# A two-layer decoder trunk with a mixture of experts on one core: fixing the experts of the second turn, and moving the first turn's phases by one place in the ring

### Which function is being tuned?

```python
def hier_moe(h, wg, bg, wr, br, w_gate, w_up, w_down):
    glog = ht @ wg + bg                              # 4 groups
    g_sel = argmax(glog)
    elog = (ht @ wr + br).reshape(t, 4, 8)[g_sel]    # 8 experts of that group
    top_v, top_i = lax.top_k(elog, 2)
    gate_w = softmax(top_v) * p_g
    eid = g_sel * 8 + top_i
    ...
    hid = silu(xb @ w_gate[e]) * (xb @ w_up[e])      # 1024 -> 512
    y = (hid @ w_down[e]) * row_gate                 # 512 -> 1024

for i in range(2):
    x = x + g1 * mixer_i(modulate(rmsnorm(x), sh1, sc1))
    x = x + g2 * hier_moe(modulate(rmsnorm(x), sh2, sc2))
```

### Which lines change?

The second turn becomes fixed as well: it holds the first blocks of experts 4 to 7. A flag for each of the four (`has`) is written by VectorE as soon as the counts are known; SyncE waits for it, and not for `route_ready`, and loads a lane if its expert has tokens. The second turn makes no lane copies and TensorE waits for its transfers directly. The rest of these experts' tokens goes into the table's turns, as for experts 0 to 3, and the first table turn is the third. Up to 17 turns are possible instead of 16. The first turn's phases 0, 1, 2 lie in the ring's places 2, 0, 1 instead of 0, 1, 2, so that its phase 5 (place 2) waits for phase 0 and no longer for phase 2, and the second turn's phases 0, 1, 2 wait for `used` 1, 2 and 5 instead of 0, 1 and 5. The preloads of the phases are issued in an order that fits. The table's arithmetic has one more operation in each use of `shift` and three writes more around the end (one of them before the table).

```diff
-MAXP = 16
+MAXP = 17
-FIRST = NSUB
+FIRST = 2 * NSUB
+        def slot(i, ph):
+            return (ph + RING - 1) % RING if isinstance(i, int) and i == 0 and ph < RING else ph % RING
         def piece(l, i, ph, at):
             ...
-            return wbuf[:, bass.ds(at + ph % RING * NSUB * PIECE, PIECE)]
+            return wbuf[:, bass.ds(at + slot(i, ph) * NSUB * PIECE, PIECE)]
+        def fixed_turn(i):
+            return isinstance(i, int) and i < 2
 # SyncE
                 for ph in range(RING + ASIDE[l], PHASES):
-                    sp.wait_ge(m.used[ph - RING], 1)
+                    sp.wait_ge(m.used[(ph + 1) % RING], 1)
                     guess(l, ph)
-                sp.wait_ge(route_ready, l + 1)
...
-                passes = sp.value_load(tab[0:1, 0:1], min_val=MINP, max_val=MAXP)
-                now = entries(0, 1, NE - 1), entries(5, 1, 1)
+                sp.wait_ge(m.tables, 1)
+                flags = [sp.value_load(has[0:1, j:j + 1], min_val=0, max_val=1) for j in range(NSUB)]
                 for ph in range(PHASES):
                     if ph < RING:
-                        sp.wait_ge(m.used[ph if ph < ASIDE[l] else ph + RING], 1)
+                        sp.wait_ge(m.used[(1, 2, 5)[ph]], 1)
                     else:
                         sp.wait_ge(m.used[ph - RING], 2)
-                    into(ph, now)
+                    for j in range(NSUB):
+                        sp.dma_start(ring(ph, j), experts_src(l)[ph // 2][(NSUB + j) * P:(NSUB + j + 1) * P,
+                                                                         (ph % 2) * PIECE:(ph % 2 + 1) * PIECE],
+                                     cond=(flags[j] > 0)).then_inc(m.landed[ph], 16)
                     if (l, ph) == (0, RING - 1):
                         ada_load(7)
+                sp.wait_ge(route_ready, l + 1)
+                passes = sp.value_load(tab[0:1, 0:1], min_val=MINP, max_val=MAXP)
 # the preloads of SyncE, layer 0 (layer 1 likewise)
-            guess(0, 1)
+            guess(0, 2)
...
-            guess(0, 0)
+            guess(0, 1)
...
-            guess(0, 2)
+            guess(0, 0)
 # VectorE, route
+                v.tensor_scalar(has[0:1, :], count[0:1, NSUB:2 * NSUB], 1.0, None, ALU.is_ge).then_inc(m.tables, 1)
...
-                def shift(q4, up, down, n):
+                def shift(turn4, q4, up, down, n):
+                    link(v.tensor_scalar(q4, turn4, float(NSUB), 0.0, ALU.subtract, ALU.max))
...
-                v.tensor_copy(valid[:, :], ps[:, 3, 3 * NB:4 * NB]).then_inc(route_ready, 1)
+                link(v.tensor_scalar(tab[0:1, TAB + 2 * NB + NSUB:TAB + 2 * NB + FIRST], dense[0:1, 1, NSUB:FIRST],
+                                     float(DC), None, ALU.mult))
+                link(v.tensor_copy(valid[:, :], ps[:, 3, 3 * NB:4 * NB]))
+                v.tensor_copy(valid[:, NSUB:FIRST], count[:, NSUB:FIRST]).then_inc(route_ready, 1)
 # VectorE, turns
-                        own = own_places(1)
-                        copy_lanes(1, 0, own)
-                        copy_lanes(1, 1, own)
                         dve.wait_ge(m.tables_mm, 2)
 # ScalarE, end of the first turn
-                        act.wait_ge(route_ready, l + 1)
-                        own = own_place(1)
-                        copy_lane(1, 0, own)
 # TensorE
-                        if first:
+                        if fixed_turn(i):
                             loaded(pe, l, i, ph)
                         else:
-                            pe.wait_ge(m.lane1, (i - 1) * PHASES + ph + 1)
-                            pe.wait_ge(m.lane23, ((i - 1) * PHASES + ph + 1) * 2)
+                            pe.wait_ge(m.lane1, (i - 2) * PHASES + ph + 1)
+                            pe.wait_ge(m.lane23, ((i - 2) * PHASES + ph + 1) * 2)
```

More of the change, by code:

```diff
@@ L179, in trunk @@
         tab = sb("tab", [1, TAB + COLS * NB], I32)
+        has = sb("has", [1, NSUB], I32)
         valid = sb("valid", [P, NB])
-        slotof = sb("slotof", [P, 2, MAXP])
+        slotof = V[:, 2252:2252 + 2 * MAXP].rearrange("p (i n) -> p i n", i=2)
         gslot = sb("gslot", [P, 2, TT])
@@ L360, in guess @@
                 for j in range(NSUB):
-                    sp.dma_start(ring(ph, j), experts_src(l)[ph // 2][j * P:(j + 1) * P,
+                    sp.dma_start(piece(l, 0, ph, j * PIECE), experts_src(l)[ph // 2][j * P:(j + 1) * P,
                                                                      (ph % 2) * PIECE:(ph % 2 + 1) * PIECE]
@@ L476, in _ @@
             sp.wait_ge(ux_mm, DC // 2)
+            guess(1, 2)
+            sp.wait_ge(ada_used, 2 * 11 + 2)
             guess(1, 1)
-            sp.wait_ge(ada_used, 2 * 11 + 2)
-            guess(1, 0)
             sp.wait_ge(gate_mm, HEADS)
@@ L485, in _ @@
             sp.wait_ge(o_mm, DC)
-            guess(1, 2)
+            guess(1, 0)
             sp.wait_ge(ht_mm, 2)
@@ L703, in copy_lane, with turn @@
                     a.activation(piece(l, i, ph, PIECE), piece(l, i, ph, own), ACT.Copy).then_inc(m.lane1, 1)
-                def turn(i, own=None):
+                def turn(i):
                     first = isinstance(i, int) and i == 0
                     second = isinstance(i, int) and i == 1
-                    if not first and not second:
+                    if not fixed_turn(i):
                         own = own_place(i)
@@ L714, in turn @@
                     for ph in range(4):
-                        if not first and not (second and ph == 0):
+                        if not fixed_turn(i):
                             repeat(ph)
@@ L725, in turn @@
                             sorted_tokens(0, b)
-                    if not first:
+                    if not fixed_turn(i):
                         repeat(4)
@@ L740, in turn @@
                             sorted_tokens(1, b)
-                        return own
-                own = turn(0)
+                turn(0)
+                turn(1)
+                act.wait_ge(route_ready, l + 1)
                 passes = act.value_load(tab[0:1, 0:1], min_val=MINP, max_val=MAXP)
-                turn(1, own)
                 with act.Fori(2, passes) as i:
@@ L1118, in route @@
                 link(v.tensor_tensor(upper_holes, filled, twos, ALU.subtract))
-                link(v.tensor_scalar(base, four, 7.0, None, ALU.add))
-                link(v.tensor_scalar(low, upper_holes, -float(NSUB), 6.0, ALU.mult, ALU.add))
+                link(v.tensor_scalar(base, four, FIRST + 3.0, None, ALU.add))
+                link(v.tensor_scalar(low, upper_holes, -float(NSUB), FIRST + 2.0, ALU.mult, ALU.add))
                 link(v.tensor_tensor(low, low, three, ALU.add))
@@ L1136, in route @@
                 link(v.tensor_tensor(k1, third, u, ALU.add))
-                link(v.tensor_scalar(spread4[:, 1, 0:3, :], spread4[:, 1, 0:3, :], float(NSUB), None, ALU.add))
+                link(v.tensor_scalar(spread4[:, 1, 0:3, :], spread4[:, 1, 0:3, :], float(FIRST), None, ALU.add))
                 link(v.tensor_tensor(classes[:, :, :], classes[:, :, :], excl, ALU.mult))
@@ L1173, in route @@
                 link(v.scalar_tensor_tensor(out=single4, in0=holes, scalar=float(NSUB), in1=multi4, op0=ALU.mult, op1=ALU.subtract))
-                link(v.tensor_scalar(holes, holes, 1.0, None, ALU.add))
+                link(v.tensor_scalar(holes, holes, 2.0, None, ALU.add))
                 link(v.tensor_scalar(both4, multi4, 2.0, float(NSUB), ALU.mult, ALU.add))
-                def shift(q4, up, down, n):
+                def shift(turn4, q4, up, down, n):
+                    link(v.tensor_scalar(q4, turn4, float(NSUB), 0.0, ALU.subtract, ALU.max))
                     link(v.tensor_scalar(up, q4, multi4[0:n, :], None, ALU.is_le))
@@ L1184, in route @@
                 up, down = slotsum[0:NB, 0:1], slotsum[0:NB, 7:8]
-                shift(turn0, up, down, NB)
+                shift(turn0, slotsum[0:NB, 2:3], up, down, NB)
                 link(v.tensor_tensor(up, up, b, ALU.add))
@@ L1259, in experts @@
                 link(v.tensor_scalar(gturn[:, :, :], gturn[:, :, :], float(NSUB), None, ALU.mult))
-                shift(gturn[:, :, :], up, down, P)
+                shift(gturn[:, :, :], r1[:, 14:16, :], up, down, P)
                 link(v.tensor_tensor(gturn[:, :, :], gturn[:, :, :], up, ALU.add))
@@ L1283, in copy_lanes, with turn @@
                     v.tensor_copy(piece(l, i, ph, 2 * PIECE), piece(l, i, ph, own[0])).then_inc(m.lane23, 1)
-                    dve.wait_ge(m.lane23, ((i - 1) * PHASES + ph) * 2 + 1)
+                    dve.wait_ge(m.lane23, ((i - 2) * PHASES + ph) * 2 + 1)
                     dve.nop(nofuse=True)
                     v.tensor_copy(piece(l, i, ph, 3 * PIECE), piece(l, i, ph, own[1])).then_inc(m.lane23, 1)
-                def turn(i, own=None):
+                def turn(i):
                     lk = Link(dve, m.link, i * EXPERT_LINKS + n0)
@@ L1296, in repeat @@
                         copy_lanes(i, ph, own)
```

(27 more changed lines are left out.)

### What did one profiled run look like?

How to read it: one execution, slowest core, us unless ns; L and a number is a source line. 1 busy time by engine, 2 the same in 40 slices (tenths; PEclk the granted TensorE clock), 3 DMA queues, 4 the chain that set the end, 5 groups by cost and what they waited for, 6 DMA issues and landing times.

```text
span 1305.3 us, 17729 instructions
## 1 busy us (share of the span) xinstructions
PE 997.9 (76%) x6356; PEld 549.1 (42%) x6356; DVE 613.1 (47%) x1035; ACT 363.7 (28%) x405; POOL 59.4 (5%) x85
## 2 busy tenths in 40 slices
PE   6999899667767766786779978988575666757766
PEld 4786786523312221231237867844231212213324
DVE  2684767344434423444442697563243334244443
ACT  2203322313222212332223251323232222223232
POOL 0000200000000000000000650020000000000000
PEclk8899979978877877878989998898798878878989
DMA  9949966998997999989999987667989999999992
GB/s 349 304 171 379 363 258 243 422 417 337 422 422 306 396 422 420 396 331 404 422 417 398 409 323 300 258 271 325 423 327 420 422 403 422 422 422 422 422 422 87
DMA packets 88437, 473.12 MB, mean 362 GB/s; under 512 B 11560, under 2 KB 22344, under 8 KB 41544
## 3 DMA queue, kind: packets, MB, share of 16 engines
q1 hardware_dynamic: 87800, 472.29, 89.6%
q10 hardware_dynamic: 592, 0.23, 0.1%
HBM read 565.82 MB, written 1.05 MB: 434 GB/s over the span
## 4 chain that ended last, share of the span: by engine, by line
DMA 38%; PE 36%; DVE 14%; SPq 5%; issue 3%; ACT 2%; DVEq 1%; ACTq 0%
DMA wbuf<-in_moe_w_up 15%; DMA wbuf<-in_moe_w_down 15%; PE ps L1667 11%; PE ps L1707 7%; PE ps L1486 4%; DVE wbuf L1283 3%; DVE wbuf L1286 3%; DMA wbuf<-in_moe_w_gate 3%; SPq L433 3%; PE ps L1499 2%; DMA adabuf<-in_ada_w 2%; PE ps L1647 2%; SPq L471 2%; DMA wbuf<-in_ada_w 1%; DVE side L865 1%
## 5 line engine op out<-in xcount | busy, mean ns | idle before, releaser
L1667 PE MATMUL ps<-wbuf,rowsum 128*32 128x512 f32 x2368 | 350.1, 751 | 208.1 <-DVE wbuf L1286 192.0
L703 ACT ACTIVATE wbuf<-wbuf 128x2048 f32 x102 | 194.7, 1912 | 456.6 <-DMA wbuf<-in_moe_w_up 215.9
L1667 PEld LDWEIGHTS ps<-wbuf,rowsum 128*32 128x32 f32 x2368 | 95.0, 152 | 459.0 <-DVE wbuf L1286 224.7
L1283 DVE COPY wbuf<-wbuf 128x2048 f32 x102 | 125.1, 1226 | 342.6 <-DMA wbuf<-in_moe_w_up 182.3
L1707 PE MATMUL ps<-wbuf,V 128*32 128x512 f32 x1152 | 145.0, 652 | 44.2 <-DVE wbuf L1286 44.2
L1286 DVE COPY wbuf<-wbuf 128x2048 f32 x102 | 125.2, 1227 | 15.0 <-DVE wbuf L1283 9.8
L1707 PEld LDWEIGHTS ps<-wbuf,V 128*32 128x32 f32 x1152 | 37.1, 118 | 141.4 <-issue 85.4
L1647 PE MATMUL ps<-sg,V 128*128 128x256 f32 x304 | 73.4, 385 | 2.7 <-DVE V L1328 2.7
L1647 PEld LDWEIGHTS ps<-sg,V 128*128 128x128 f32 x304 | 55.2, 191 | 25.7 <-issue 15.0
L1486 PE MATMUL ps<-side,wbuf 128*128 128x256 f32 x256 | 57.4, 388 | 0.8 <-ACT side L621 0.8
L1486 PEld LDWEIGHTS ps<-side,wbuf 128*128 128x128 f32 x256 | 49.9, 195 | 8.1 <-issue 1.0
(11 more groups left out here) (344 smaller groups left out, 1007.4 us busy)
## 6 DMA issues: line engine op xcount, KB each, us to landing
wbuf<-in_moe_w_gate SPq DMA_DIRECT2D x152, 1024.0 KB
wbuf<-in_moe_w_up SPq DMA_DIRECT2D x144, 1024.0 KB
wbuf<-in_moe_w_down SPq DMA_DIRECT2D x144, 1024.0 KB
adabuf<-in_ada_w SPq DMA_DIRECT2D x18, 2048.0 KB, 13.2
wbuf<-in_ada_w SPq DMA_DIRECT2D x3, 4096.0 KB, 19.0
wbuf<-in_cm_w SPq DMA_DIRECT2D x8, 1024.0 KB, 12.5
side<-in_moe_w_up SPq DMA_DIRECT2D x8, 1024.0 KB, 8.6
adabuf<-in_moe_w_down SPq DMA_DIRECT2D x8, 1024.0 KB, 9.5
```

The lines of the kernel that those rows point to most:

```text
L703: a.activation(piece(l, i, ph, PIECE), piece(l, i, ph, own), ACT.Copy).then_inc(m.lane1, 1)
L1283: v.tensor_copy(piece(l, i, ph, 2 * PIECE), piece(l, i, ph, own[0])).then_inc(m.lane23, 1)
L1667: last = mm(ps[SLOTS * j:SLOTS * (j + 1), bank, :], xg[:, SLOTS * j:SLOTS * (j + 1), 4 * h + k], piece(l, i, ph, j * PIECE)[:, k * F:(k + ...
```

### How long did it take before?

| | before |
|---|---|
| time, median of three | 1305.42 us |
| profiled execution: its own time / span | 1307.04 / 1305.3 us |
| PE busy | 997.9 us (76%) |
| VectorE busy / ScalarE busy | 613.1 us (47%) / 363.7 us (28%) |
| moved by the main DMA queue | 472.29 MB, mean of all 362 GB/s |
| chain of waits: DMA / PE / DVE | 38% / 36% / 14% |
| turns of both layers (multiplications of `hid`, L1306) | 19 |
| lane copies by ScalarE (L703) | 102, 1912 ns each |
| lane copies by VectorE (L1283 and L1286) | 102 each, 1226 and 1227 ns each |

### Faster or slower?

Run time went up by 2.2%.

| | before | after |
|---|---|---|
| time, median (four runs each) | 1305.24 us | 1333.2 us (1327.28 to 1338.5) |
| ratio after / before | | 1.0216, 95% interval 1.0169 to 1.0263 |
| profiled execution: its own time / span | 1307.04 / 1305.3 us | 1336.59 / 1334.9 us |
| turns of both layers | 19 | 20 |
| bytes of the main DMA queue | 472.29 MB | 472.29 MB |

The page of the changed kernel first: busy time and share of each engine, the transfer rate in 40 slices, the main queue, and two groups of instructions (line, engine, operation, count, then busy time and mean ns of one, then the idle time before them).

The account below looks back on a forecast made before the run. The prediction took the kernel behind the router as bound by transfers at 422 GB/s. Gains of 5 us (layer 0) and 3.5 us (layer 1), less 0.5 us for table arithmetic, made 8 us, so 1297 us, range 1290 to 1324 us.

Parts of the forecast that it names:

- an empty expert "may cost a turn more": Fixed lanes of experts 4 to 7: an expert without tokens leaves a lane unused and may cost a turn; no price.
- a second load of an expert with over 32 tokens: Experts 4 to 7: 6.3 MB or 15 us more; one gives about 1310 us, two 1322; none only a little likelier.
- "holes": Transfer gaps left by turns with shared loads: they would take up some of the second loads' time; no size given.
- The earlier start of the second turn: Handover from first turn: without two lane copies, second turn starts 3 to 5 us sooner; 5 (layer 0), 3.5 (layer 1) summed.
- the longer table arithmetic: Table computation before the table's turns: costs under 1 us, entered in the sum as 0.5 us.
- Issuing the loads earlier: Handover: phase 5 about 8 us sooner, second turn's first two phases land some 10 us sooner; not all kept.
- Behind the router the stage is held by transfers: Expert stage: transfers run at 422 GB/s in most of it, and the chain goes through the landing of weights.
- The other removed copies lay under transfers: Removed lane copies other than the two before the second turn's start: hidden under transfers, with no term in the sum.

### Why was the prediction wrong?

**The main cause.** The prediction said 1297 us, a gain of 8 us. The kernel takes 1333.2 us, 28 us more, because an expert whose lane is now fixed has no tokens. Expert 5 is empty in layer 1 and its lane runs idle. Before, the 32 blocks behind the first turn filled eight turns exactly; with four more in fixed lanes 28 would be left, seven turns, but only three are there, so 29 are left and need eight. So layer 1 needs ten turns instead of nine and 472.4 us instead of 444.3 us. With other counts in those lanes (the first and last group of eight experts exchanged in layer 1, no empty lane) the changed kernel took 1303.8 us beside 1306.1 us before, a ratio of 1.0003 (0.9985 to 1.0021), with 19 turns. With one lane too many in layer 1 and nothing else changed, the old kernel took 1322.79 us, a ratio of 1.0147 (1.0115 to 1.018), with 20 turns and not a byte more. Both ways round the time follows the number of turns.

**The step that failed: an empty expert "may cost a turn more".** The prediction named this in one clause, with no price, and left it out of its sum and of its range, whose end of 1324 us came from second loads. It deserved more weight: by bytes there were 61 loads for 64 experts, so at least three experts were not loaded at all, being empty; the first turn's eight, four in each layer, are always loaded. If the three fall anywhere among the other 56, the chance that at least one is among the eight concerned (experts 4 to 7 of both layers) is 0.38, an estimate from these counts. The reference's counts show 74 blocks in the 76 lanes of 19 turns, and layer 1 with 36 blocks in 36 lanes, none to spare.

A turn more isn't free though no byte is added. This is one turn of the changed kernel in the stretch with the hole, between the `hid` multiplications at 1131.09 and 1166.24 us (length, busy times of PE, PEld, DVE, ACT and POOL, granted clock, DMA share, GB/s):

```profile
1131.00:1166.00 35.00, 29.20 (x216) 11.48 (x216) 18.43 (x20) 13.31 (x10) 0.00 (x0) 0.90 0.64 230
```

It shares loads, so few bytes are asked for. TensorE is busy for 29.2 of 35 us, and the chain of waits from 1128 to 1170 us is 72% TensorE, 12% lane copies and 10% transfers, while the transfers run at 230 GB/s: 16 us of the 35 without any. The same bytes spread over more turns leave more such gaps. In layer 1 the time without transfers rose from 36.9 to 64.8 us. The old kernel with one lane too many puts the price of a turn at 17 to 20 us. Another 7 us stand in the second turn's stretch, with 18 transfers instead of 24; that part is read from the profile and no run shows it alone.

**The rival that was priced, a second load of an expert with over 32 tokens, did not occur.** The queue moved 472.29 MB both times, and experts 4 to 7 have at most 12 tokens. Its working was loose too. 15 us on 1297 us give 1312 us, and twice that 1327 us, where the prediction had 1310 and 1322 us, with the rest left to "holes" without a figure. And with one expert in eight over the limit, of eight experts none has a chance of 0.34 and exactly one 0.39, so that no second load was not the likelier of the two.

**The earlier start of the second turn, "3 to 5 us", was 0.5 to 1.3 us.** The prediction said that the turn's start hangs on two lane copies that stand ahead of the tokens' layout. So it was in the old kernel, but TensorE's work before it moved as well. These rows of the old kernel's timeline (start, us, engine, line, operation) show TensorE's small product L1716 and VectorE's copy of it, L1314, which stands behind the lane copies; layer 0, then layer 1:

```profile
251.83 0.97 PE L1716 MATMUL ps<-V,sg 128*128 128x32 f32 x8
256.93 0.18 DVE L1314 COPY slotof<-ps 128x32 f32<-128x32 f32 x1
```

```profile
895.47 0.97 PE L1716 MATMUL ps<-V,sg 128*128 128x32 f32 x8
896.17 1.23 DVE L1286 COPY wbuf<-wbuf 128x2048 f32 x1 [0.21 <-DVE wbuf L1283]
897.31 0.18 DVE L1314 COPY slotof<-ps 128x32 f32<-128x32 f32 x1
```

In layer 0 the product ends at 252.80 us and the lane copies hold up its use by 4.1 us, as forecast; in layer 1 it ends at 896.44 us, and they hold it up by 0.9 us only. The same two instructions in the changed kernel, where `slotof` lies in `V`:

```profile
255.48 0.97 PE L1728 MATMUL ps<-V,sg 128*128 128x34 f32 x8
```

```profile
896.93 0.98 PE L1728 MATMUL ps<-V,sg 128*128 128x34 f32 x8
```

```profile
897.95 0.19 DVE L1325 COPY V<-ps 128x34 f32<-128x34 f32 x1 [8.03 <-PE ps L1728]
```

VectorE now sits idle for 8.03 us and is released by TensorE: the start hangs on TensorE. Counted from the layer's first gather, the product ends 3.0 us later than before in layer 0 (55.28 instead of 52.27 us) and 0.3 us later in layer 1. That leaves about 1.1 and 0.6 us. As measured, the second turn began 60.2 us after the first gather instead of 61.5 us in layer 0, and 60.4 instead of 60.9 us in layer 1.

Two things took the 3.0 us. One is the longer table arithmetic: from the first gather to the `hid` product went 33.8 us instead of 33.0 us in layer 1 and as much more in layer 0, 0.9 us later in each, where the sum took 0.5 us for both, and now ahead of everything that follows. The other is TensorE's first half of the down product, 2.0 us longer in layer 0 on a lower granted clock. Rows of TensorE's timeline, before and then after:

```profile
236.97 3.64 PE L1707 MATMUL ps<-adabuf,V 128*32 128x512 f32 x32 [0.69 <-ACT V L729]
```

```profile
238.57 5.66 PE L1719 MATMUL ps<-adabuf,V 128*32 128x512 f32 x32 [0.69 <-ACT V L741]
```

The granted clock was 1.00 over 236 to 241 us before and 0.66 over 238 to 245 us after: 1.00 is the level of 2.4 GHz, and 0.66 a mean between this and 1.2 GHz. It was no single event. In layer 0 these 32 matmuls took 3.64 us in all three profiles with the old code there and 5.66, 5.71 and 5.56 us in all three with the changed code. TensorE had waited 1.20 to 1.24 us for VectorE ahead of `hid`'s transposition in the first three and 1.99 to 2.01 us in the others. In layer 1 the changed code took 5.88, 5.31 and 5.66 us, and the old code 6.41, 3.64 and 6.46 us at nearly equal waits of 1.43, 1.47 and 1.42 us. So the wait alone doesn't decide it, and what does stays open. It bears on the lane copies too. In the old kernel with the two groups exchanged, where the 32 matmuls took 3.64 us in layer 1, the copies held up the small product's use by 3.7 us there (its end at 895.24 us, L1320 at 898.98 us), and not by 0.9 us. So 3 to 5 us stood behind the copies where TensorE ran at full clock, and the step that failed is that TensorE's own time before them was taken as unchanged.

**Issuing the loads earlier did what was said and was worth nothing that can be measured.** In layer 0 phase 5 was issued at 214.33 us instead of 220.56 and the second turn at 219.73 instead of 229.36. But the second turn's third phase waits for the first turn's end and its fourth for the turn's own start, as the prediction said. From the layer's first gather the first turn's end came 3.0 us later in layer 0 and 0.3 us later in layer 1, and the second turn's start only 1.3 and 0.5 us sooner. The hole only changed place. These are the issues of transfers in layer 1, old kernel and then changed:

```profile
869.44 5.50 SPq L433 DMA_DIRECT2D wbuf<-in_moe_w_gate  x8
887.75 22.64 SPq L433 DMA_DIRECT2D wbuf<-in_moe_w_up  x8
```

```profile
859.76 4.35 SPq L456 DMA_DIRECT2D wbuf<-in_moe_w_gate  x8
889.22 21.37 SPq L456 DMA_DIRECT2D wbuf<-in_moe_w_up  x8
```

The gate weights are asked for 9.7 us sooner, the up weights 1.5 us later, in a layer that began 1.1 us later. With no lane empty the trade is seen in the rates of layer 1: the changed kernel moved 366 GB/s over 842 to 882 us, where the old one had 299, and 236 GB/s over 882 to 912 us, where the old one had 316. With the changed kernel's second turn waiting for the table again (and no empty lane) the ratio to the kernel before was 0.9996 (0.9975 to 1.0017), against 1.0003 with the early loads: the same within the noise.

**What was right.** Behind the router the stage is held by transfers: 422 GB/s in long stretches. The Trainium skill, "DMA: Bandwidth & Descriptors", section "Bandwidth", has 425 GB/s for one core streaming 16 MB with the pair's other core idle; this trace agrees with its 422. The other removed copies lay under transfers: in the changed kernel without an empty lane VectorE's busy time fell from 613.1 to 586.8 us, and the time stayed (ratio 1.0003).

**What stays open.** Layer 0, which needs ten turns either way, took 465.6 to 465.8 us from the first gather to the last turn's `hid` in three profiles of kernels with the old code there, and 461.9, 466.1 and 459.6 us in three with the changed code. The shortest is the one whose second turn waits for the table again, so it isn't the early loads that shorten it. Some microseconds may be gained there in some executions; the whole times don't show it.

### What carries over to other kernels?

Where work of unknown size is packed into turns, fixing a slot ahead of the counts gives up the right to fill it: before doing so, count the units, the slots and the slack of the last turn, on the real counts if they can be had. A turn has a price even if it adds no byte, as soon as a turn's own work takes longer than the transfers in it; here that was 17 to 20 us. And a transfer that is issued earlier brings a gain only if what its ring place waits for next moves as well.

The Trainium skill, "Perfetto Trace Analysis", section "Optimization Strategy", says to find the gaps on the engine that one optimizes for and the semaphore that ends them, and then to make that dependency start sooner or complete faster. Here the gaps in the transfers, 36.9 us against 64.8 us of layer 1, show where the loss lies.

### What did the runs show of the hardware?

Nothing of the chip itself was unexpected in kind. One size was: the same 32 matmuls of 128x512 (first half of the first turn's down product) took 3.64 us at a granted clock of 1.00, and 5.3 to 6.5 us where the granted clock over the 6 or 7 us around them was 0.54 to 0.76. In layer 0 all three profiles of the changed code had the slow form and all three of the old code the fast one. That moved the end of the first turn by 2 us, more than the 1.3 us that the change kept there.
